# Depthwise convolution of one layer: from two engines to 32-column matmul tiles fed by shifted copies

## The chip, the cores and the metric

The kernel is one program on one core of a Trainium2 chip. The metric is the device time of an execution in microseconds; of the kernel before, three runs gave a median of 3433.88 us (3433.67 to 3441.03).

## The reference

The network is a chain of two blocks: two layers of one kind and four of another, each with a mixer and an MLP, at 256 tokens, model width 1024. Only one of the six mixers is touched, the convolution layer (the second layer of the second block), which runs on 512 columns: 256 latent tokens and 256 context tokens, convolved apart.

```python
def conformer_conv(h, w_pw1, b_pw1, w_dw, b_dw, ln_g, ln_b, w_pw2, b_pw2):
    z = h @ w_pw1 + b_pw1
    a, gt = jnp.split(z, 2, axis=-1)
    u = a * jax.nn.sigmoid(gt)
    u = lax.conv_general_dilated(u, w_dw[:, None, :], window_strides=(1,),
                                 padding=[(CONV_PAD, CONV_PAD)],
                                 dimension_numbers=('NWC', 'WIO', 'NWC'),
                                 feature_group_count=D_MODEL) + b_dw
    u = jax.nn.silu(layer_norm(u, ln_g, ln_b))
    return u @ w_pw2 + b_pw2
```

The convolution has 31 taps, is centred (15 zeros at each side) and depthwise: each of the 1024 channels has its own 31 weights. All is float32.

## The kernel before

Activations lie with channels on partitions: a tensor of width 1024 is eight tiles (`KD`) of 128 partitions by 512 columns (`T2`, two sequences of `S` = 256). Weights stream in slabs of 2 x 128 rows by 512 columns (512 KB) through `raw_t`, four buffers (`NRAW`). ScalarE rounds a slab to its high half (line 1133), VectorE subtracts it to get the low half (line 1788, `cut_lo`), both two slabs (`LEAD`) ahead of TensorE, into three pairs of buffers (`NPAIR`), and TensorE multiplies high by high, low by high and high by low (lines 706 to 708). A product is 4 slabs for 512 output channels, four banks of 512 columns.

Every engine runs its program in the order in which it is written, and waits for semaphores counted in a dry run. `mid={i: ...}` hangs work behind the i-th slab of a product on an engine. SP's order of loads is made by a sort: TensorE's program appends each load in the order of use to `k.order`, and SP issues them sorted by the place of the use that frees their buffer (`free_at`). A slab load waits for the low half of the slab four before it (line 2712).

`conv_layer` has four products of `w_pw1`: value and gate for channel tiles 0 to 3, then value and gate for tiles 4 to 7. ScalarE evacuates the value into `u_pad` (line 1607), 286 columns per sequence with the zeros at both ends, and the gate into `scr_t` (line 1617). The sigmoid is a bound on VectorE (line 2496), three ScalarE passes of 128x2048 (lines 1228 to 1232), and a product on VectorE (`glu`, line 2502).

Then the depthwise convolution is shared. VectorE does tiles 0 to 4 (`depthwise`, lines 2512 and 2516): per tap a multiply-add of 128x512 into `y`; tiles 0 and 1 begin inside the second pair of products. TensorE does tiles 5, 6 and 7 (line 1030): per tap a matmul with a 128x128 diagonal, accumulated in one bank. ScalarE makes the diagonals from the identity, four taps in a buffer of two (line 1629), and adds the bias on evacuation (line 1633).

Behind it the mean over channels is eight matmuls with ones (line 1039), the mean is subtracted (line 2539), then come the norm, the gain, the silu, the split into high and low halves `yh`, and the product with `w_pw2`. `fill`, `mod_add` and `mod_rows` find no work left in this layer: the modulation that they compute had ended in an earlier layer. In this layer TensorE takes a bank in a rotation of seven, each freed by its evacuation.

Line 628 and line 654 are of other stages: products whose left operand has 32 columns, four into the four quarters of one bank.

Of the kernel before, what the change touches and what calls it, by code (L numbers as in the profile page):

```python
# [11 lines left out]
P = 128  # L12
D = 1024
KD = D // P
S = 256
# [17 lines left out]
PADDED = S + 2 * CONV_PAD  # L33
# [8 lines left out]
def spans(sizes):  # L42
    at, out = 0, {}
    for name, n in sizes:
# [10 lines left out]
    ("gla_b_g", 2 * 2 * GLA_HEADS), ("gla_g_head", 2 * 2), ("b_pw1", 2 * KD), ("w_dw", CONV_W * KD), ("b_dw", KD),  # L55
# [6 lines left out]
                   ("pick", 64), ("eps", 1), ("one", 1),  # L62
# [5 lines left out]
def shape_constants():  # L68
# [29 lines left out]
    put("pick", (np.arange(64) == 32)[None, :])  # L98
    put("eps", EPS)
# [216 lines left out]
class Kernel:  # L316


    def __init__(self, nc, io, ctx):
# [45 lines left out]
        self.raw_in, self.bg_in, self.x_in = signals("raw_in", NRAW), signals("bg_in", NBG), signals("x_in", 4)  # L365
        (self.con_in, self.vec_in, self.mem_in, self.ctx_in, self.pool_w_in, self.pool_inv_in, self.sgu_w_in,
# [11 lines left out]
        self.every = [s for s in (*self.raw_in, *self.bg_in, *self.x_in, self.con_in, self.vec_in, self.mem_in,  # L378
# [51 lines left out]
        for g in range(2):  # L430
# [23 lines left out]
                       y=tiles(st, "y", KD, T2), yh=halves(st, "yh", KD, T2),  # L454
                       diag=tiles(st, "diag", 2, 4 * P))
# [126 lines left out]
DW_DVE = ((0, 1), (2, 3), (4,))  # L582
DW_PE = (5, 6, 7)
DW_GROUP = 4
# [15 lines left out]
def tensor_program(k, nc, pe):  # L600
# [416 lines left out]
    def conv_layer(layer):  # L1017
# [5 lines left out]
        for n in DW_PE:  # L1023
            bank = take(("dw", n))
            pe.wait_ge(*k.mix_dve.at(("glu", n // 4)))
            for j0 in range(0, CONV_W, DW_GROUP):
                i = DW_PE.index(n) * -(-CONV_W // DW_GROUP) + j0 // DW_GROUP
                pe.wait_ge(*k.mix_act.at(("diag", i)))
                for j in range(j0, min(j0 + DW_GROUP, CONV_W)):
                    ins = nc.tensor.matmul(bank.rearrange("p (s t) -> p s t", s=2),  # L1030
                                           c["diag"][:, i % 2, (j - j0) * P:(j - j0 + 1) * P],
                                           c["u"][:, n, :, j:j + S], start=(j == 0), stop=(j == CONV_W - 1))
                ins.then_inc(*k.mix_pe.up(("diag", i), *([("dw", n)] if j0 + DW_GROUP >= CONV_W else [])))
            fill(2, ("dw", n))
        bank = take("mean")
        order = (5, 6, 7, 0, 1, 2, 3, 4)
        for i, n in enumerate(order):
            pe.wait_ge(*(k.mix_act if n in DW_PE else k.mix_dve).at(("y", n)))
            ins = nc.tensor.matmul(bank, k.ones, c["y"][:, n, :], start=(i == 0), stop=(i == KD - 1))
# [71 lines left out]
def scalar_program(k, nc, act):  # L1111
# [486 lines left out]
    def conv_layer(layer):  # L1598
# [24 lines left out]
        for n in DW_PE:  # L1623
            for j0 in range(0, CONV_W, DW_GROUP):
                i = DW_PE.index(n) * -(-CONV_W // DW_GROUP) + j0 // DW_GROUP
                if i > 1:
                    act.wait_ge(*k.mix_pe.at(("diag", i - 2)))
                for j in range(j0, min(j0 + DW_GROUP, CONV_W)):
                    ins = nc.scalar.activation(c["diag"][:, i % 2, (j - j0) * P:(j - j0 + 1) * P], k.ident, ACT.Copy,
                                               scale=k.vec("w_dw", j * KD + n))  # L1630
                ins.then_inc(*k.mix_act.up(("diag", i)))
# [142 lines left out]
def vector_program(k, nc, dve):  # L1774
# [711 lines left out]
    def conv_layer(layer):  # L2486
# [18 lines left out]
        def depthwise(chunks, j0, j1):  # L2505
            for j in range(j0, min(j1, CONV_W)):
                for n in chunks:
                    out = c["y"][:, n, :].rearrange("p (s t) -> p s t", s=2)
                    event = ("y", n) if j == CONV_W - 1 else ("dw", n, j)
                    if j == 0:  # L2510
                        dve.wait_ge(*k.mix_dve.at(("glu", n // 4)))
# [337 lines left out]
```

## Time and profile before

| | |
|---|---|
| median of three runs | 3433.88 us |
| the profiled execution's own time | 3435.12 us |
| its span | 3433.6 us |
| mean granted TensorE clock | 0.953 |
| TensorE matmul busy | 3102.7 us (90%) |
| VectorE busy | 2157.3 us (63%) |
| ScalarE busy | 1464.3 us (43%) |

Busy time counts instructions of an engine, a share is of the span. TensorE's time is also told as the clock that it was granted, 1.00 for the full one. A float32 matmul stands as two records of matmul and two of weight load, a product of rounded halves as one. A row of waits says how long an engine was idle before an instruction and which instruction ended that.

### The profile page before, as it was taken

What the parts mean: (1) busy time and instruction counts of PE and PEld (TensorE: products, weight loads), DVE (VectorE), ACT (ScalarE), POOL (GpSimd) and SP (SyncE); (2) the same over time, 40 slices, a digit from 0 to 9 for tenths busy, and PEclk for the clock granted to TensorE, in tenths of its full rate; (3) what the DMA queues carried; (4) which work ended last, traced back from release to release, by engine and by line L of the source; (5) the groups of instructions that cost most, each with busy time, mean ns of one, the idle gap of its engine ahead of it and who ended that gap; (6) DMA issues with size and microseconds to landing.
All of it is one profiled execution on the core that took longest, in us unless ns stands there. A gap on an engine that the chain in (4) does not pass through costs nothing. (4 is left out here: it accounts for less than half of the span.)

```text
span 3433.6 us, 43837 instructions
## 1 busy us (share of the span) xinstructions
PE 3102.7 (90%) x17964; PEld 2561.7 (75%) x17964; DVE 2157.3 (63%) x3270; ACT 1464.3 (43%) x2338; POOL 0.2 (0%) x4
## 2 busy tenths in 40 slices
PE   6899987799997998999997699999978999978899
PEld 6789976688995666888773378887746888755799
DVE  5658766355865556767559466666555757556655
ACT  5446555155645434313243543233553323253544
POOL 0000000000000000000000000000000000000000
PEclk9899989999998998999998799999999999989999
DMA  6455553454553212555420034553102555331464
GB/s 198 130 153 165 169 158 116 160 171 131 180 162 111 68 50 82 167 175 172 154 80 19 10 117 162 172 168 123 61 1 77 164 171 171 117 97 31 125 189 154
DMA packets 226424, 436.09 MB, mean 127 GB/s; under 512 B 14672, under 2 KB 51792, under 8 KB 226224
## 3 DMA queue, kind: packets, MB, share of 16 engines
q1 hardware_dynamic: 223616, 428.83, 39.8%
q10 hardware_dynamic: 2608, 4.46, 0.4%
q8 instruction: 142, 2.33, 0.3%
q14 instruction: 58, 0.48, 0.0%
HBM read 432.19 MB, written 1.05 MB: 126 GB/s over the span
## 5 line engine op out<-in xcount | busy, mean ns | idle before, releaser
L1788 DVE TENSOR_TENSOR wlo_t<-raw_t,whi_t 128x1024 fp32r<-128x1024 f32 (+2 forms) x640 | 753.5, 1187 | 882.6 <-ACT whi_t L1133 881.4
L1133 ACT ACTIVATE whi_t<-raw_t 128x1024 fp32r<-128x1024 f32 (+2 forms) x640 | 652.5, 1027 | 1180.0 <-PE bank L708 1115.6
L706 PE MATMUL bank<-xn_hi,whi_t 128*128 128x256 f32 (+1 forms) x2720 | 920.2, 338 | 90.5 <-DVE xn_lo L2321 34.7
L707 PE MATMUL bank<-xn_lo,whi_t 128*128 128x256 f32 (+1 forms) x2720 | 905.3, 333 | 0.0
L708 PE MATMUL bank<-xn_hi,wlo_t 128*128 128x256 f32 (+1 forms) x2720 | 904.8, 333 | 0.0
L706 PEld LDWEIGHTS bank<-xn_hi,whi_t 128*128 128x128 f32 x2720 | 524.9, 193 | 175.1 <-issue 68.8
L707 PEld LDWEIGHTS bank<-xn_lo,whi_t 128*128 128x128 f32 x2720 | 525.0, 193 | 49.3 <-issue 2.2
L708 PEld LDWEIGHTS bank<-xn_hi,wlo_t 128*128 128x128 f32 x2720 | 524.3, 193 | 48.4
L706 PE MATMUL bank<-mlp_hi,whi_t 128*128 128x512 f32 (+1 forms) x1024 | 373.2, 364 | 0.0
L708 PE MATMUL bank<-mlp_hi,wlo_t 128*128 128x512 f32 (+1 forms) x1024 | 371.4, 363 | 0.0
L707 PE MATMUL bank<-mlp_lo,whi_t 128*128 128x512 f32 (+1 forms) x1024 | 371.3, 363 | 0.0
L1835 DVE SCALAR_TENSOR_TENSOR mod_acc<-bg_t,silu_c,mod_acc 128x1024 f32<-128x1024 f32 x252 | 311.9, 1279 | 0.0
L706 PEld LDWEIGHTS bank<-mlp_hi,whi_t 128*128 128x128 f32 x1024 | 193.2, 189 | 39.9 <-issue 10.1
L708 PEld LDWEIGHTS bank<-mlp_hi,wlo_t 128*128 128x128 f32 x1024 | 193.3, 189 | 30.3
L707 PEld LDWEIGHTS bank<-mlp_lo,whi_t 128*128 128x128 f32 x1024 | 193.3, 189 | 29.6
L2638 DVE TENSOR_TENSOR mlpt<-mlpt 128x1024 f32<-128x1024 f32 (+1 forms) x64 | 69.7, 1089 | 61.7 <-ACT mlpt L1717 61.7
L1717 ACT ACTIVATE mlpt<-bank 128x512 f32<-128x512 f32 (+1 forms) x128 | 69.1, 540 | 85.4 <-DVE mlp_lo L2642 69.4
L700 PE MATMUL bank<-whi_t,xn_hi 128*128 128x512 f32 (+2 forms) x272 | 104.7, 385 | 0.4 <-DVE wlo_t L1788 0.4
L1030 PE MATMUL bank<-u_pad,diag 128*128 128x512 f32 x186 | 86.5, 627 | 19.6 <-DVE u_pad L2502 15.6
L2516 DVE SCALAR_TENSOR_TENSOR y<-u_pad,vec_t,y 128x512 f32<-128x512 f32 x150 | 102.9, 741 | 1.1
L702 PE MATMUL bank<-whi_t,xn_lo 128*128 128x512 f32 (+2 forms) x272 | 103.3, 380 | 0.0
L701 PE MATMUL bank<-wlo_t,xn_hi 128*128 128x512 f32 (+2 forms) x272 | 103.2, 379 | 0.0
(415 smaller groups left out, 4179.5 us busy)
## 6 DMA issues: line engine op xcount, KB each, us to landing
bg_t<-in_w_mod SPq DMA_DIRECT2D x192, 512.0 KB, 3.9
raw_t<-in_w_mlp_in SPq DMA_DIRECT2D x128, 512.0 KB, 4.6
raw_t<-in_w_mlp_out SPq DMA_DIRECT2D x128, 512.0 KB, 4.8
raw_t<-in_ffn_w_up SPq DMA_DIRECT2D x80, 512.0 KB, 4.4
raw_t<-in_gla_w_in SPq DMA_DIRECT2D x48, 512.0 KB, 3.6
raw_t<-in_ffn_w_down SPq DMA_DIRECT2D x44, 512.0 KB, 4.5
raw_t<-in_xattn_wkv SPq DMA_DIRECT2D x32, 512.0 KB, 4.7
raw_t<-in_od_w_in SPq DMA_DIRECT2D x24, 512.0 KB, 4.1
```

The source lines that it names most:

```text
L700: nc.tensor.matmul(out, x_hi, hi[:, kk - k0, :], start=start, stop=False)
L701: nc.tensor.matmul(out, x_hi, lo[:, kk - k0, :], start=False, stop=False)
L702: ins = nc.tensor.matmul(out, x_lo, hi[:, kk - k0, :], start=False, stop=stop)
L706: nc.tensor.matmul(out, hi[:, kk - k0, col], x_hi, start=start, stop=False)
L707: nc.tensor.matmul(out, hi[:, kk - k0, col], x_lo, start=False, stop=False)
L708: ins = nc.tensor.matmul(out, lo[:, kk - k0, col], x_hi, start=False, stop=stop)
L1030: ins = nc.tensor.matmul(bank.rearrange("p (s t) -> p s t", s=2), c["diag"][:, i % 2, (j - j0) * P:(j - j0 + 1) * P], c["u"][:, n, :, j:j ...
L1133: nc.scalar.activation(k.pair[s % NPAIR][0][:, 0:size], k.raw[s % NRAW][:, 0:size], ACT.Copy).then_inc(*k.w_hi.up(s))
L1788: nc.vector.tensor_tensor(lo, k.raw[s % NRAW][:, 0:size], hi.bitcast(F32), ALU.subtract).then_inc(*k.w_lo.up(s))
L1835: ins = nc.vector.scalar_tensor_tensor(out=acc, in0=w, scalar=c, in1=acc, op0=ALU.mult, op1=ALU.add)
L2516: nc.vector.scalar_tensor_tensor(out=out, in0=c["u"][:, n, :, j:j + S], scalar=k.vec("w_dw", j * KD + n), in1=out, op0=ALU.mult, op1=ALU.a ...
L2638: nc.vector.tensor_tensor(t, t, t, ALU.mult).then_inc(*k.mix_dve.up(("mlp square", layer, half, i)))
```

## The change

The whole depthwise convolution goes to TensorE, in another form. A tap index is written as j = 4r + c with r from 0 to 7 and c from 0 to 3 (a 32nd tap is zero). A tile of 128 channels is cut in four strips of 32 channels. For strip i, a buffer of 128 partitions holds four copies of its 32 rows of `u`, copy c shifted by c columns. One matmul then multiplies 128 rows (32 channels, 4 taps) by 512 columns with a left operand of 128x32, four stacked 32x32 diagonals, and lands on partitions 32i to 32i + 31 of the bank. Eight steps r, each reading the buffer 4r columns further, and four strips i make a tile: 32 float32 matmuls instead of 31.

- The copies (`load_strips`) are DMAs from SBUF to SBUF in SP's queue: for two channel tiles 16 DMAs, each of 32 partitions x 2 tiles x 572 elements. There are three buffers; group m (tiles 2m, 2m + 1) waits for `glu` of its half, and the fourth group for tile 1 on TensorE as well. In the sort, the first three groups come behind the load of the second slab of `w_pw2`, and the fourth behind four more slab loads.
- The diagonals of a tile are one VectorE product of 128x1024 (`diagonals`), the identity of 32 by the weights, both broadcast; two buffers. The weights are laid out for it on the host, padded to 32 taps.
- VectorE's `depthwise` and ScalarE's diagonals go. `glu(0)` moves behind the second slab of its product, diagonals 0 and 1 behind the fourth; the other diagonals come after `glu(1)`.
- ScalarE evacuates all eight tiles with the bias. The mean takes them in order 0 to 7.
- `u_pad` has 288 columns per sequence. `y` shares its memory (a tile is written when its copies have been read), and `yh` that of the copies. The constants grow by 32 columns, the vectors by 8.

```diff
--- before.py
+++ after.py
@@ -30,7 +30,9 @@
-PADDED = S + 2 * CONV_PAD
+PADDED = S + 32
+SHIFTED = 2 * PADDED - 4
+STRIP = 32
...
-    ("gla_b_g", 2 * 2 * GLA_HEADS), ("gla_g_head", 2 * 2), ("b_pw1", 2 * KD), ("w_dw", CONV_W * KD), ("b_dw", KD),
+    ("gla_b_g", 2 * 2 * GLA_HEADS), ("gla_g_head", 2 * 2), ("b_pw1", 2 * KD), ("w_dw", 32 * KD), ("b_dw", KD),
+                   ("pick", 64), ("ident32", STRIP), ("eps", 1), ("one", 1),
+    put("ident32", (i[:, None] % STRIP) == np.arange(STRIP)[None, :])
...
+        self.strips_in = signals("strips_in", 3)
...
@@ -451,8 +455,12 @@
         self.cv = dict(u=tile(st, "u_pad", KD * 2 * PADDED).rearrange("p (k s t) -> p k s t", k=KD, s=2),
-                       y=tiles(st, "y", KD, T2), yh=halves(st, "yh", KD, T2),
-                       diag=tiles(st, "diag", 2, 4 * P))
+                       diag=tiles(st, "diag", 2, 32 * STRIP))
+        self.cv["y"] = self.cv["u"].rearrange("p k s t -> p (k s t)")[:, 0:KD * T2].rearrange("p (k t) -> p k t", k=KD)
+        inner = ExitStack()
+        self.cv["strips"] = tile(inner, "strips", 6 * 8 * PADDED).rearrange("p (b n i t) -> p b n i t", b=3, n=2, i=4)
+        inner.close()
+        self.cv["yh"] = halves(st, "yh", KD, T2)
@@ -579,9 +587,6 @@
-DW_DVE = ((0, 1), (2, 3), (4,))
-DW_PE = (5, 6, 7)
-DW_GROUP = 4
@@ -1020,23 +1025,27 @@
         for half in range(2):
             product("conv_w_pw1", ("pa", half), k.xn, ready, T2)
             product("conv_w_pw1", ("pg", half), k.xn, ready, T2)
-        for n in DW_PE:
+        k.conv_slabs = loaded[0] - 1
+        for n in range(KD):
+            if n % 2 == 0:
+                k.order.append(("strips", n // 2))
             bank = take(("dw", n))
-            pe.wait_ge(*k.mix_dve.at(("glu", n // 4)))
-            for j0 in range(0, CONV_W, DW_GROUP):
-                i = DW_PE.index(n) * -(-CONV_W // DW_GROUP) + j0 // DW_GROUP
-                pe.wait_ge(*k.mix_act.at(("diag", i)))
-                for j in range(j0, min(j0 + DW_GROUP, CONV_W)):
-                    ins = nc.tensor.matmul(bank.rearrange("p (s t) -> p s t", s=2),
-                                           c["diag"][:, i % 2, (j - j0) * P:(j - j0 + 1) * P],
-                                           c["u"][:, n, :, j:j + S], start=(j == 0), stop=(j == CONV_W - 1))
-                ins.then_inc(*k.mix_pe.up(("diag", i), *([("dw", n)] if j0 + DW_GROUP >= CONV_W else [])))
-            fill(2, ("dw", n))
+            pe.wait_ge(*k.mix_dve.at(("diag", n)))
+            pe.wait_ge(*k.strips_in[n // 2 % 3].at(n // 2))
+            for r in range(8):
+                for i in range(4):
+                    col = (4 * r + i) * STRIP
+                    strip = c["strips"][:, n // 2 % 3, n % 2, i, :].rearrange("p (s t) -> p s t", s=2)
+                    ins = nc.tensor.matmul(
+                        bank[STRIP * i:STRIP * i + STRIP, :].rearrange("p (s t) -> p s t", s=2),
+                        c["diag"][:, n % 2, col:col + STRIP], strip[:, :, 4 * r:4 * r + S],
+                        start=(r == 0), stop=(r == 7))
+            ins.then_inc(*k.mix_pe.up(("dw", n)))
+            fill(1, ("dw", n))
         bank = take("mean")
-        order = (5, 6, 7, 0, 1, 2, 3, 4)
-        for i, n in enumerate(order):
-            pe.wait_ge(*(k.mix_act if n in DW_PE else k.mix_dve).at(("y", n)))
-            ins = nc.tensor.matmul(bank, k.ones, c["y"][:, n, :], start=(i == 0), stop=(i == KD - 1))
+        for n in range(KD):
+            pe.wait_ge(*k.mix_act.at(("y", n)))
+            ins = nc.tensor.matmul(bank, k.ones, c["y"][:, n, :], start=(n == 0), stop=(n == KD - 1))
         ins.then_inc(*k.mix_pe.up("mean"))
         fill(3, "mean")
         norm("ln", T2)
@@ -1620,15 +1629,7 @@
             product("conv_w_pw1", evac_a)
             product("conv_w_pw1", evac_gate)
             sigmoid(k.scr_t[:, 0:4 * T2], 1.0, k.mix_dve.at(("glu bounded", half)), ("glu", half))
-        for n in DW_PE:
-            for j0 in range(0, CONV_W, DW_GROUP):
-                i = DW_PE.index(n) * -(-CONV_W // DW_GROUP) + j0 // DW_GROUP
-                if i > 1:
-                    act.wait_ge(*k.mix_pe.at(("diag", i - 2)))
-                for j in range(j0, min(j0 + DW_GROUP, CONV_W)):
-                    ins = nc.scalar.activation(c["diag"][:, i % 2, (j - j0) * P:(j - j0 + 1) * P], k.ident, ACT.Copy,
-                                               scale=k.vec("w_dw", j * KD + n))
-                ins.then_inc(*k.mix_act.up(("diag", i)))
+        for n in range(KD):
             act.wait_ge(*k.mix_pe.at(("dw", n)))
             nc.scalar.activation(c["y"][:, n, :], k.banks.of(("dw", n)), ACT.Identity, bias=k.vec("b_dw", n)).then_inc(
                 *k.mix_act.up(("y", n)))
@@ -2502,38 +2503,27 @@
                 ins = nc.vector.tensor_tensor(u, u, k.scr[j].rearrange("p (s t) -> p s t", s=2), ALU.mult)
             ins.then_inc(*k.mix_dve.up(("glu", half)))
 
-        def depthwise(chunks, j0, j1):
-            for j in range(j0, min(j1, CONV_W)):
-                for n in chunks:
-                    out = c["y"][:, n, :].rearrange("p (s t) -> p s t", s=2)
-                    event = ("y", n) if j == CONV_W - 1 else ("dw", n, j)
-                    if j == 0:
-                        dve.wait_ge(*k.mix_dve.at(("glu", n // 4)))
-                        nc.vector.tensor_scalar(out, c["u"][:, n, :, 0:S], k.vec("w_dw", n), k.vec("b_dw", n), ALU.mult,
-                                                ALU.add).then_inc(*k.mix_dve.up(event))
-                    else:
-                        dve.wait_ge(*k.mix_dve.at(("dw", n, j - 1)))
-                        nc.vector.scalar_tensor_tensor(out=out, in0=c["u"][:, n, :, j:j + S],
-                                                       scalar=k.vec("w_dw", j * KD + n), in1=out, op0=ALU.mult,
-                                                       op1=ALU.add).then_inc(*k.mix_dve.up(event))
+        def diagonals(n):
+
+            if n > 1:
+                dve.wait_ge(*k.mix_pe.at(("dw", n - 2)))
+            taps = k.vec("w_dw", 32 * n, 32).unsqueeze(2).to_broadcast([P, 32, STRIP])
+            nc.vector.tensor_tensor(c["diag"][:, n % 2, :].rearrange("p (r c) -> p r c", c=STRIP),
+                                    k.con("ident32").unsqueeze(1).to_broadcast([P, 32, STRIP]), taps,
+                                    ALU.mult).then_inc(*k.mix_dve.up(("diag", n)))
 
         product("conv_w_pw1")
         product("conv_w_pw1")
         glu_bounded(0)
         p = begin_product("conv_w_pw1")
-        group(p, 0, mid={0: lambda: glu(0), 1: lambda: depthwise((0, 1), 0, 3), 2: lambda: depthwise((0, 1), 3, 6),
-                         3: lambda: depthwise((0, 1), 6, 9)})
-        p = begin_product("conv_w_pw1")
-        group(p, 0, mid={i: lambda i=i: depthwise((0, 1), 9 + 3 * i, 12 + 3 * i) for i in range(4)})
+        group(p, 0, mid={1: lambda: glu(0), 3: lambda: (diagonals(0), diagonals(1))})
+        product("conv_w_pw1")
         glu_bounded(1)
-        depthwise((0, 1), 21, 27)
         glu(1)
-        depthwise((0, 1), 27, CONV_W)
-        mod_add(("dw", 5))
-        depthwise((2, 3), 0, CONV_W)
-        mod_add(("dw", 6))
-        depthwise((4,), 0, CONV_W)
-        mod_add(("dw", 7))
+        for n in range(KD):
+            if n + 2 < KD:
+                diagonals(n + 2)
+            mod_add(("dw", n))
         dve.wait_ge(*k.mix_act.at("mean"))
         for n in range(KD):
             nc.vector.tensor_tensor(c["y"][:, n, :], c["y"][:, n, :], k.scr[7], ALU.subtract).then_inc(
@@ -2729,12 +2719,26 @@
             dst = k.bg[i % NBG].rearrange("p k n -> p (k n)")
         nc.sync.dma_start(dst, src).then_inc(*k.bg_in[i % NBG].up(i, by=16))
 
+    def load_strips(m):
+
+        sp.wait_ge(*k.mix_dve.at(("glu", m // 2)))
+        if m >= 3:
+            sp.wait_ge(*k.mix_pe.at(("dw", 2 * (m - 3) + 1)))
+        for i in range(4):
+            src = k.cv["u"][STRIP * i:STRIP * i + STRIP, 2 * m:2 * m + 2].rearrange("p n s t -> p n (s t)")
+            for j in range(4):
+                nc.sync.dma_start(k.cv["strips"][STRIP * j:STRIP * j + STRIP, m % 3, :, i, 0:SHIFTED],
+                                  src[:, :, j:j + SHIFTED]).then_inc(
+                    *k.strips_in[m % 3].up(*([m] if i == j == 3 else []), by=16))
+
     used = {item: at for at, item in enumerate(k.loads)}
     slab_ahead = NRAW + LEAD
 
     def free_at(item):
 
         kind, i = item
+        if kind == "strips":
+            return (used[kind, i - 3], 3) if i >= 3 else (*free_at(("slab", k.conv_slabs + LEAD)), i)
         ahead = slab_ahead if kind == "slab" else NBG
         if i < ahead:
             return (i - ahead, 0)
@@ -2751,6 +2755,8 @@
     for kind, i in sorted(k.loads, key=free_at):
         if kind == "mod":
             load_mod(i)
+        elif kind == "strips":
+            load_strips(i)
         elif i >= NRAW:
             load_slab(i)
     sp.wait_ge(*k.evac_dve.at(("x", ("half", LAYERS2 - 1, 1), KD - 1)))
@@ -2808,9 +2814,11 @@
-                      ("w_dw", "conv_w_dw_2"), ("b_dw", "conv_b_dw_2"), ("ln_g", "conv_ln_g_2"),
+                      ("b_dw", "conv_b_dw_2"), ("ln_g", "conv_ln_g_2"),
+    taps = np.concatenate([a["conv_w_dw_2"].reshape(CONV_W, D), np.zeros((32 - CONV_W, D), np.float32)])
+    put("w_dw", taps.reshape(8, 4, KD, 4, STRIP).transpose(1, 4, 2, 0, 3).reshape(P, -1))
```

## Rows read from the trace of the kernel before

**Rows 1.** The page: engines' busy time, and the depthwise multiply-adds of VectorE.

```profile
PE 3102.7 (90%) x17964; PEld 2561.7 (75%) x17964; DVE 2157.3 (63%) x3270; ACT 1464.3 (43%) x2338; POOL 0.2 (0%) x4
...
L2516 DVE SCALAR_TENSOR_TENSOR y<-u_pad,vec_t,y 128x512 f32<-128x512 f32 x150 | 102.9, 741 | 1.1
```

**Rows 2.** By stretch: length, busy us of each engine, clock, DMA share, GB/s.

```profile
1780.00:1800.00 20.00, 20.00 (x89) 16.41 (x88) 20.00 (x29) 7.15 (x9) 0.00 (x0) 1.00 0.35 106
1800.00:1829.50 29.50, 14.37 (x63) 11.46 (x61) 29.50 (x43) 13.04 (x17) 0.00 (x0) 0.80 0.25 71
```

**Rows 3.** Waits, 1755 to 1990 us: total us, times, longest.

```profile
ACT diag L1629 <- PE bank L1030: 49.6, 18, 8.4
...
DVE y L2539 <- ACT scr_t L1638: 28.2, 1, 28.2
...
PE bank L1030 <- DVE u_pad L2502: 15.6, 1, 15.6
...
PE bank L1030 <- ACT diag L1629: 4.1, 2, 2.0
```

**Rows 4.** Timeline behind the last input product: start, us, instruction, idle before.

```profile
1813.98 0.40 PE L708 MATMUL bank<-xn_hi,wlo_t 128*128 128x512 f32 x1
...
1814.39 0.37 SPq L2712 DMA_DIRECT2D raw_t<-in_conv_w_pw  x1
1814.41 0.69 ACT L1617 ACTIVATE scr_t<-bank,vec_t 128x512 f32<-128x512 f32 x1 [0.69 <-PE bank L708]
1818.25 1.22 DVE L2496 TENSOR_SCALAR scr_t<-scr_t 128x2048 f32<-128x2048 f32 x1
...
1827.35 2.48 DVE L2502 TENSOR_TENSOR u_pad<-u_pad,scr_t 128x512 f32<-128x512 f32 x4
...
1829.93 1.19 PE L1030 MATMUL bank<-u_pad,diag 128*128 128x512 f32 x1 [15.56 <-DVE u_pad L2502]
```

**Rows 5.** Timeline of TensorE: the third depthwise tile and the mean.

```profile
1891.93 28.57 PE L1030 MATMUL bank<-u_pad,diag 128*128 128x512 f32 x62 [2.03 <-ACT diag L1629]
...
1920.34 7.03 PE L1039 MATMUL bank<-y,con_t 128*128 128x512 f32 x16
```

**Rows 6.** Timeline of TensorE at matmuls of 32 columns.

```profile
604.60 1.07 PE L628 MATMUL bank<-bg_t,silu_c 128*32 128x256 f32 x16
...
766.07 0.64 PE L628 MATMUL bank<-bg_t,silu_c 128*32 128x256 f32 x8
...
1410.21 0.40 PE L708 MATMUL bank<-xn_hi,wlo_t 128*128 128x512 f32 x1
1410.54 1.06 PE L654 MATMUL bank<-mod_acc,con_t 128*32 128x512 f32 x8
1411.53 0.50 PE L706 MATMUL bank<-xn_hi,whi_t 128*128 128x512 f32 x1
```

**Rows 7.** Busy time in a stretch of the first GLA layer.

```profile
1174.50:1214.50 40.00, 38.03 (x364) 19.61 (x364) 25.58 (x60) 7.91 (x14) 0.00 (x0) 1.00 0.08 28
```

**Rows 8.** Line 1788: ns min/median/max, first and last start.

```profile
L1788 DVE TENSOR_TENSOR wlo_t<-raw_t,whi_t x8: 1215/1218/1229, 1779.3 to 1813.1; 128x1024 fp32r<-128x1024 f32 x8
```

**Rows 9.** Timelines of ScalarE and VectorE: first half's sigmoid, a later slab.

```profile
1770.46 0.69 ACT L1617 ACTIVATE scr_t<-bank,vec_t 128x512 f32<-128x512 f32 x1 [0.68 <-PE bank L708]
1771.18 1.23 DVE L2496 TENSOR_SCALAR scr_t<-scr_t 128x2048 f32<-128x2048 f32 x1 [3.84 <-ACT scr_t L1617]
...
1776.43 1.92 ACT L1232 ACTIVATE scr_t<-scr_t 128x2048 f32<-128x2048 f32 x1
...
1787.00 1.06 ACT L1133 ACTIVATE whi_t<-raw_t 128x1024 fp32r<-128x1024 f32 x1 [4.43 <-PE bank L708]
```

**Rows 10.** DMAs: GB/s in 0.5 us slices from 0; small loads; first loads.

```profile
GB/s 0 0 0 27 190 213 231 231 270 326 328 305 251 341 329 378 367 370 325 274 336 418 410 410 397 401 426 379 367 360 356 348 346 350 346 348 287 195 244 195
...
raw_t<-in_gla_w_g SPq DMA_DIRECT2D x8, 128.0 KB, 2.1
...
L2744 SPq DMA_DIRECT2D x<-in_xT x4: 445/462/469, 0.7 to 2.2; - x4
```

More of the change, by code:

```diff
@@ L61 @@
 CON, NCON = spans([("ident", P), ("ones", P), ("head_ones", P), ("causal", P), ("upto", P), ("rope_swap", P),
-                   ("pick", 64), ("eps", 1), ("one", 1),
+                   ("pick", 64), ("ident32", STRIP), ("eps", 1), ("one", 1),
                    ("level", P * len(INV_LEVELS)), ("gla_mask", 2 * GLA_C), ("restart", T2), ("cos", S), ("sin", S),
@@ L377, in __init__ @@
             signal(n) for n in ("evac_dve", "norm_dve", "mod_dve", "att_dve", "mix_dve"))
-        self.every = [s for s in (*self.raw_in, *self.bg_in, *self.x_in, self.con_in, self.vec_in, self.mem_in,
+        self.every = [s for s in (*self.raw_in, *self.strips_in, *self.bg_in, *self.x_in, self.con_in, self.vec_in, self.mem_in,
                                   self.ctx_in, self.pool_w_in, self.pool_inv_in, self.sgu_w_in, self.row_in,
```

## The prediction

> **What bounds the kernel now.** I read the page's busy times first [rows 1]: TensorE is busy nine tenths of the span, VectorE under two thirds, so on the whole a stage is worth what TensorE runs or waits in it. Then the stretches of the one convolution layer [rows 2]. TensorE is full with the input products, at a granted clock of 1.00; in the next stretch it is busy for only 14.4 of 29.5 us. From 1829.9 to 1920.3 it runs depthwise matmuls [rows 4, 5]: three channel tiles of eight, while VectorE does the other five beside them, 150 multiply-adds of 0.74 us [rows 1]. The waits of the stretch [rows 3] say who sets the end: VectorE waited 28.2 us for the mean, so its five tiles were done at 1899.9 (1928.0 less 28.2), long before TensorE's three; TensorE waited 15.6 us for the gate (glu, line 2502) and twice for diagonals, 4.1 us in all. So the stage's length is: idle from 1814.2 to 1829.9, three times 28.6 us plus two waits, mean from 1920.34 [rows 4, 5]. Everything behind 1920.34 (mean, norm, last product) hangs on it in series and is not touched. A depthwise matmul with a 128x128 diagonal is two records, 62 records are 28.57 us [rows 5]: that is 31 taps at 0.86 us and 1.9 us lost at the low clock (1.2 GHz) after the 2.0 us wait.
>
> **What TensorE does instead.** Each tile is now 8 steps of 4 matmuls, each of 128 rows by 32 columns into its own 32 partitions of the bank. All is decided by whether four such column tiles run at once. The trace has that form in the modulation's sums: 8 records of 256 columns take 0.64 us, 16 take 1.07 us [rows 6], so 8 more cost 0.43 us. A record of 512 columns on the whole array costs 0.43 us (26.7 / 62 from rows 5), of 256 half of it; eight in series would be 1.7 us. With 512 columns, 8 records (4 matmuls) end 0.99 us after they began, the start of the next product (1410.54 to 1411.53, [rows 6]). Twice 0.43 is 0.86 us for a step of 512 columns; 8 steps are 6.88 us, eight tiles 55.0 us, at the full 2.4 GHz, which TensorE has as it comes out of the products without a gap. Entering and leaving the form costs about 0.1 us (1410.54 against the expected 1410.44). Bounds: no row has 512 such pairs of load and matmul on end. The densest long stretch has 364 pairs in 40 us, 0.110 us each [rows 7]; that would be 56.3 us, +1.3. [...]
>
> The Trainium skill (TensorE: Matmul & The Clock Gate, Part 3, "Measured speedup vs the span model") lists 3.07x for four row tiles and 2.38x for three column tiles. By 3.07x a tile would be 27.5 / 3.07 = 9.0 us and the stage 16.7 us longer, 3401 us. The step from 8 to 16 records in this trace speaks for a full four times; 9.0 us stays a rival below.
>
> **When it may begin.** It needs diagonals 0 and 1, and the shifted copies for tiles 0 and 1. The diagonal is one VectorE product of 128x1024, priced as the weights' split at 1.22 us [rows 8]. VectorE has lost 150 multiply-adds of 0.74 us and is free: the split of the product's fourth slab needs ScalarE's half, done at 1788.1 (1787.00 + 1.06, [rows 9]), so with VectorE free it ends at about 1789.4, and both diagonals are done by 1792. glu(0) moves behind one split, to 1781.7 to 1784.2; nobody needs it sooner. The copies stand in SP's queue behind the load of the second slab of pw2, which waits for that same split: it is issued at 1789.5, and the copies of tiles 0 to 3 from 1789.9 on. Behind them in SP's queue stand the copies of tiles 4 and 5, waiting for glu(1), then four slab loads for pw2 (the last was issued at 1814.39 [rows 4] and all are used only behind mean and norm, after 1920, so their delay is free), then the last copies, which need depthwise tile 1 done as well.
>
> glu(1) comes earlier too. In the first half VectorE's bound follows the last evacuation's start by 0.72 us and ScalarE ends its three passes 7.9 us after it (1770.46, 1771.18, 1776.43 + 1.92, [rows 9]); in the second half VectorE was late (1818.25 after 1814.41). Free now, glu(1) runs 1822.4 to 1824.9 instead of 1827.35 to 1829.8 [rows 4]. Diagonal 2 follows at 1826.1, needed at 1828.1.
>
> **What the copies cost.** One group serves two tiles: 16 DMAs of 32 partitions x 2 x 572 x 4 B = 146 KB, 2.34 MB together. SP takes 0.46 us for an issue of the nearest kind [rows 10], so 7.4 us a group; the data is the question, since the trace has no copy from SBUF to SBUF and none of 32 partitions. Call the data time of a group G. Fast end: the best slices of the start carry about 400 GB/s over 128 partitions, G = 5.9, so issue sets 7.4. Slow end: a lone 128 KB load lands in 2.1 us [rows 10]; one after the other that is 2.2 us per copy, G = 35. Nearest are the first loads of the kernel, 256 KB each, four on end: the slices 2.0 to 4.0 us carry 190, 213, 231 and 231 GB/s, mean 216, G = 10.8, which I take. First bytes come 1 us after an issue (27 GB/s in the slice before 2.0).
>
> Against need: TensorE starts tile 0 at 1814.3 and wants a new group every 13.8 us: 1814.3, 1828.1, 1841.8, 1855.6. Groups 0 and 1 stream from 1791, landing at 1802 and 1813. Group 2 streams from 1826 to 1837: 5 us to spare. Then the four slabs, 2.1 MB at about 370 GB/s (slices from 6.5 us on), 5.7 us, and group 3 lands at 1826 + 2G + 5.7 = 1853.3: 2.3 us to spare. G may be 12.0 before TensorE waits at all.
>
> The Trainium skill (SBUF — State Buffer, "Door 1: The DMA port swizzle") says a transfer over 32 partitions uses 8 of 16 ports, 189 GB/s at 1 MiB, and that two transfers do not combine; G would be 12.4, a wait of 0.9 us, an estimate from that page. No row here shows it, but it is the rule that speaks against this change, for smaller copies may be worse.
>
> **The sum.** Depthwise 1814.3 + 55.0 = 1869.3, 0.1 to leave the form, mean's first matmul at 1869.4 instead of 1920.3: -50.9. The mean reads tile 7 last, 6 us after its start; ScalarE has evacuated it (0.69 us) by then. Evacuations grow from 3 to 8, but ScalarE lost 93 diagonals and each hides under the next tile; if one were late, a bank would still be free, seven in rotation. The y tiles lie on u now, but each is written after its copies are consumed. Constants grow by 20 KB: +0.1 at the start. Sum -50.8. The profiled execution took 3435.12 us (span 3433.6), 1.2 over the median of 3433.88; -50.8 gives 3384.3 from it and 3383.1 from the median. I say **3385**, rounded up since every remaining unknown of it adds.
>
> **Rivals.**
> *Copies somewhat slow.* G above 12: at 14 (167 GB/s) group 3 lands at 1859.7, TensorE waits 4.1 us and loses about 1.9 more at the low clock as after the 2.0 us wait of before: 3390. At 18 (130 GB/s) group 2 is late by 2.2 us and group 3, landing 1867.7, by 7.8; with clock the depthwise ends at 1883.4: 3399. At 23.4 (100 GB/s) groups stand in line from the start, end about 1906: 3421. For: half as many partitions and small DMAs; against: nothing but the 216 GB/s of full-height loads.
> *Copies one after the other, slower than before.* If each DMA waits for the one before to land, G = 35, the queue runs 1790 + 4 x 35 + 5.7 = 1936, plus 13.8 of matmuls and 2 of clock: 1952, +31, 3466 us. It decides from G = 27.2 (1.7 us per copy), where 1790 + 4G + 5.7 + 15.8 is 1920.3. Against it: the kernel's four first loads, which stand on end in the same queue, carry 216 GB/s, and loads that wait for each other would carry 131 KB per 2.1 us, 62 GB/s.
> *Column tiles less than four at once.* At 9.0 us a tile, 3401; wholly one after the other, 27.5 us a tile, 220 us, +114, 3549. Against: rows 6.
> *It does not do what it says* (SP's order delays a slab that TensorE needs, or a tile waits for VectorE): the slabs of pw1 all stand before the copies, so 3385 to 3390.
>
> **Chances.** Forecast, 3382 to 3388: 0.56. Copies somewhat slow, 3388 to 3421: 0.26, two thirds of it under 3405. In series: 0.06. Column tiles slower: 0.07, of which 0.01 wholly in series. Not as said: 0.05. Range 3381 to 3405. About 0.2%, 7 us, is what a measurement can tell from none; only the in-series cases and a sliver of the slow ones lie at or above 3427: faster 0.90, same 0.02, slower 0.08.
>
> **What would show it.** The profile after should have about 512 matmul records on the depthwise line, a tile every 6.9 us, starting at 1814.3; diagonals of 1.2 us on VectorE; copies issued from 1789.9 and 1825, landing within 2.3 us of issue when unqueued; no wait of TensorE for them and PEclk at 1.00 from 1780 to 1927. A TensorE wait for the copies before tiles 4 or 6 is the first rival, a spacing of 2 us between landings the second, a tile of 9 us the third. The forecast is wrong if the mean starts after 1875.

## The result, and the profile after

The changed kernel takes 3406.4 us (median of 4 runs, 3400.6 to 3410.2) against 3436.7 us for the kernel before beside it (4 runs, 3433.7 to 3441.0): a ratio of 0.9913, 95% interval 0.9898 to 0.9927. It is faster, by 30 us where 50 were forecast, and it lies 1.4 us above the upper end of the range. The profiled execution of the changed kernel is the longest of its four (3410.2 us), so the profiles below differ by less than the medians.

From the page of the changed kernel (the answer to [rows 1]): busy us of each engine, share of the span, instructions.

```profile
span 3408.9 us, 44325 instructions
PE 3096.8 (91%) x18290; PEld 2551.5 (75%) x18290; DVE 2062.3 (60%) x3123; ACT 1438.7 (42%) x2250; POOL 0.2 (0%) x4
```

VectorE lost 95 us of work. TensorE lost only 6, although its depthwise matmuls fell from three times 28.6 us [rows 5] to 55.3: 30 us less there, so 24 more elsewhere. First the stage itself. Waits of 1780 to 1960 us, the same columns as [rows 3]:

```profile
ACT u_pad L1634 <- PE bank L1039: 45.2, 7, 8.8
...
DVE diag L2511 <- PE bank L1039: 24.9, 5, 5.6
...
PE bank L711 <- DVE yh_lo L2553: 11.2, 2, 9.7
```

TensorE waits no more for the gate or for a diagonal: ScalarE and VectorE wait for it. Groups of PE instructions from 1825 to 1893 us (busy us, mean ns of one, idle before and what ended it):

```profile
L1039 PE MATMUL bank<-strips,diag 128*32 128x512 f32 x512 | 55.3, 592 | 2.5 <-DMA strips<-u_pad 2.5
...
L1048 PE MATMUL bank<-u_pad,con_t 128*128 128x512 f32 x16 | 7.1, 599 | 0.0
```

By stretch (the columns of [rows 2]) the clock is at its high level throughout, and the copies, with four slab loads among them, fill the DMA engines up to the wait:

```profile
1825.00:1852.00 27.00, 27.00 (x253) 8.22 (x256) 7.31 (x8) 8.46 (x7) 0.00 (x0) 1.00 0.52 128
1852.00:1866.00 14.00, 14.00 (x136) 4.16 (x128) 2.45 (x2) 1.38 (x2) 0.00 (x0) 1.00 0.98 232
1866.00:1890.00 24.00, 21.41 (x148) 7.86 (x144) 1.23 (x1) 2.15 (x4) 0.00 (x0) 1.00 0.02 6
```

The timelines show when: last gate evacuation, bound, sigmoid, gate (answers to [rows 4]), then TensorE's last two depthwise tiles and the mean (answer to [rows 5]).

```profile
1825.11 0.69 ACT L1626 ACTIVATE scr_t<-bank,vec_t 128x512 f32<-128x512 f32 x1 [0.72 <-PE bank L713]
...
1825.83 1.23 DVE L2497 TENSOR_SCALAR scr_t<-scr_t 128x2048 f32<-128x2048 f32 x1 [3.96 <-ACT scr_t L1626]
...
1831.07 1.91 ACT L1241 ACTIVATE scr_t<-scr_t 128x2048 f32<-128x2048 f32 x1
...
1833.01 2.49 DVE L2503 TENSOR_TENSOR u_pad<-u_pad,scr_t 128x512 f32<-128x512 f32 x4 [5.95 <-ACT scr_t L1241]
...
1868.88 13.94 PE L1039 MATMUL bank<-strips,diag 128*32 128x512 f32 x128 [2.47 <-DMA strips<-u_pad]
...
1882.75 7.13 PE L1048 MATMUL bank<-u_pad,con_t 128*128 128x512 f32 x16
```

The depthwise stage runs from 1825.0 to 1882.7: 57.7 us, that is 55.2 of matmuls and 2.5 of waiting before the seventh tile. The forecast had it at 55.1. But it had it begin at 1814.3, where the kernel before ends its input products [rows 4], and here those products end 10.7 us later (last evacuation 1825.11 instead of 1814.41). A second loss of that size stands behind the stage: from the evacuation of the mean to the end the kernel before takes 1506.2 us, the changed one 1519.0. So the profile's account is +10.7 ahead, -48.2 in the stage (1825.11 to 1889.92 instead of 1814.41 to 1927.40), +12.8 behind: -24.7 in the span. Nearly all that is missing was lost in parts of the kernel that the diff does not touch.

What is slower there is seen in a product's matmuls themselves. One line of the weight products in 60 us of the same MLP product, before and after (count; ns least, median, most; first and last start). It issues every third matmul.

```profile
L706 PE MATMUL bank<-xn_hi,whi_t x86: 388/392/496, 1560.0 to 1619.5; 128*128 128x512 f32 x86
```

```profile
L711 PE MATMUL bank<-xn_hi,whi_t x85: 392/397/497, 1559.7 to 1619.9; 128*128 128x512 f32 x85
```

Before, 59.5 us over 85 steps are 0.700 us for three matmuls; after, 60.2 over 84 are 0.717. That is 2.4% more, 0.0167 us a triple. There are 1,152 such triples of 128x512 with the normalised input as moving operand, so 19 us in all, while TensorE waits for nothing. Medians of the starts from one matmul to the next are 0.229 and 0.234 us. The MLPs' second products, whose moving operand is another tile, keep 0.227 us in both traces; that tile moves along with the slabs and lies a multiple of 256 bytes behind them in both kernels.

The diff adds 32 columns to the constants and 8 to the vectors, 160 bytes a partition. These two tiles are allocated behind the input x and the normalised input xn, and ahead of everything else. So xn stays at byte 17,536 of its partition, and the rounded weight slabs, which are the matmuls' other operand, move from byte 77,120 to 77,280. What may count is the distance of these two operands. It is 59,584 bytes before and 59,744 after, which leaves 192 and 96 against a multiple of 256.

### The profile page after: what moved, and what is told of

The parts are those of the page before. It is cut to its first block and busy times, and to the rows that moved or that the text cites. A ratio compares the mean times of both kernels' runs of the same rounds, so it can differ in the third digit from the quotient of the medians.

```text
span 3408.9 us, 44325 instructions
## 1 busy us (share of the span) xinstructions
PE 3096.8 (91%) x18290; PEld 2551.5 (75%) x18290; DVE 2062.3 (60%) x3123; ACT 1438.7 (42%) x2250; POOL 0.2 (0%) x4
## 5 line engine op out<-in xcount | busy, mean ns | idle before, releaser
L711 PE MATMUL bank<-xn_hi,whi_t 128*128 128x256 f32 (+1 forms) x2720 | 929.6, 342 | 88.2 <-DVE xn_lo L2322 34.3
L711 PEld LDWEIGHTS bank<-mlp_hi,whi_t 128*128 128x128 f32 x1024 | 193.2, 189 | 39.9 <-issue 10.1
L711 PE MATMUL bank<-hid_hi,whi_t 128*128 128x256 f32 x352 | 100.0, 284 | 3.0 <-DVE wlo_t L1789 3.0
L712 PE MATMUL bank<-hid_lo,whi_t 128*128 128x256 f32 x352 | 99.6, 283 | 0.0
```

The lines of the kernel that those rows point to most:

```text
L711: nc.tensor.matmul(out, hi[:, kk - k0, col], x_hi, start=start, stop=False)
L712: nc.tensor.matmul(out, hi[:, kk - k0, col], x_lo, start=False, stop=False)
```

## The experiments

**E1 to E4: only the placement.** Each adds one unused tile behind the vectors, in the kernel before (E1) or in the changed one (E2 to E4):

```
-        self.vec_t = tile(ctx, "vec_t", NVEC)
+        self.vec_t = tile(ctx, "vec_t", NVEC); tile(ctx, "pad_t", 40)
```

with 40, 24, 40 and 88 columns.

> The kernel before with 40 unused fp32 columns (160 bytes a partition) put behind the vectors, so that weight slabs, scratch and every stage tile lie 160 bytes higher, as they do in the changed kernel; the normalised input stays where it was. No instruction is added or changed. Theory A (placement): the changed kernel's products that read the normalised input run one 128x512 matmul each 0.2343 us instead of 0.2289 because of this shift alone. Some 3,470 such matmuls x 0.0054 us = 19 us, a little more with the 256-column products: 3453 to 3460 us, and the 0.2343 us cadence in this trace. Theory B (the slower products come from what the change added: 64 copies on SP's queue, more semaphores, a busier memory): nothing here changes, 3437 us and 0.2289 us. Theory C (chance between two executions): 3437 us within 0.2%.

Measured 3453.7 us (5 runs, 3452.8 to 3457.5) against 3436.6, ratio 1.0056, interval 1.0042 to 1.0070. The kernel before loses 17 us by an empty tile of 160 bytes. Its triple is 59.5 us over 83 steps, 0.717 us, as in the changed kernel:

```profile
L706 PE MATMUL bank<-xn_hi,whi_t x84: 392/397/497, 1559.9 to 1619.4; 128*128 128x512 f32 x84
```

Its last gate evacuation stands at 1823.49, 9.1 us behind the kernel before. Theories B and C fall.

> The changed kernel with 24 unused fp32 columns (96 bytes) behind the vectors: weight slabs, scratch and stage tiles lie 256 bytes above where the kernel before has them. Theory A (placement, with a period of 256 bytes or less): the 128x512 matmuls of the normalised input are back at 0.229 us, and the time is 3406 - 19 to 22 = 3384 to 3388 us. If the period is 512 bytes or more the cadence may be any value, and the time between 3378 and 3410. Theory B and C: 3406 us, 0.2343 us.

> The changed kernel with 40 unused columns (160 bytes): slabs and stage tiles 320 bytes above where the kernel before has them, which puts the weight slabs at the same place within 128, 256 and 512 bytes as the normalised input. The MLP's second products, whose moving and stationary operands already lie alike, show 0.2267 us in both traces. Theory A': what counts is how the two operands lie to each other, and alike is best: 0.2267 us, 3,470 x 0.0076 = 26 us below the changed kernel, 3378 to 3382 us. Theory A without that: 0.229 us and 3384 to 3388 us. Theory B and C: 3406 us.

> The changed kernel with 88 unused columns (352 bytes): slabs and stage tiles exactly 512 bytes above where the kernel before has them. Theory A with any period up to 512 bytes: cadence 0.229 us and 3384 to 3388 us, the surest of the three pads. Theory B and C: 3406 us, 0.2343 us.

Measured 3390.5 (ratio 0.9869, interval 0.9855 to 0.9882), 3375.9 (0.9830, 0.9817 to 0.9844) and 3388.5 us (0.9863, 0.9849 to 0.9876). The change itself is the same in all three. The sure pad, E4, gives what placement had cost: 17.9 us. E3 is the best and its triple, 59.7 us over 86 steps, is 0.694 us:

```profile
L711 PE MATMUL bank<-xn_hi,whi_t x87: 389/389/499, 1560.0 to 1619.7; 128*128 128x512 f32 x87
```

Alike is best for 512 columns, as A' said. For 256 columns it is not: their median spacing is 0.120 us in E3 against 0.118 in E2, E4 and the kernel before. This should take back a part of E3's gain; no run shows how much.

**E10 and E11: the distance or the place, and what the kernel before could have had.** E10 puts the 160 bytes ahead of x, so that xn moves along with the slabs; E11 is E1 with 16 columns instead of 40.

> The kernel before with the 160 bytes of E1 put in front of the input and the normalised input instead of behind them: the slabs lie at exactly the addresses they have in E1 and in the changed kernel, and the normalised input moves with them. Theory (the distance of the two operands decides): 0.229 us a matmul and 3437 us, as the kernel before. Rival (the place of the slabs or of the stage tiles themselves decides): 0.2343 us and 3454 us, as E1.

> The kernel before with 16 unused columns (64 bytes) behind the vectors: the weight slabs lie a multiple of 256 bytes (233 x 256) above the normalised input. Theory: 0.2267 us a 128x512 matmul instead of 0.229, which is worth some 3,470 x 0.0022 = 8 us, plus the projections that have the slab as their moving operand (816 of them, 0.233 to 0.227 us, 5 us), less what the 128x256 matmuls lose (0.1178 to 0.1199 us, some 4,500, of which much lies beside other work): 3424 to 3430 us. Rival: no change, 3437 us.

Measured 3435.8 us (10 runs; ratio 0.9994, 0.9985 to 1.0003) and 3426.5 us (8 runs; 0.9972, 0.9962 to 0.9982). E10 has the slabs at E1's addresses and none of E1's loss; so the distance decides, not the place:

```profile
L706 PE MATMUL bank<-xn_hi,whi_t x86: 388/388/503, 1559.8 to 1619.4; 128*128 128x512 f32 x86
```

E11 came out at the middle of its expectation: an empty tile of 64 bytes is worth 10 us to the kernel before.

**E5: the last four slab loads behind all copies.** On top of E3:

```
         if kind == "strips":
-            return (used[kind, i - 3], 3) if i >= 3 else (*free_at(("slab", k.conv_slabs + LEAD)), i)
+            return (*free_at(("slab", k.conv_slabs + LEAD)), i)
```

> E3 (the changed kernel with 160 bytes of padding) with one line of SyncE's order changed: the fourth group of copies is issued directly behind the third, ahead of the four slab loads of 0.5 MB each that stood between them (2.2 us of issue, 2 MB of data). Theory: in E3 the matrix engine waits between the sixth and the seventh tile (4.3 us from start to start of their halves instead of 3.43 in E3, 6.1 in the changed kernel) because the fourth group is issued at 1838.0 and lands last; with the slabs behind it it lands some 8 us sooner and the wait goes: 3376 - 0.9 = 3375 us, all tiles 6.87 us apart. Rival: the group is bound by its own issue (0.6 to 0.79 us a copy) and the wait for the buffers' last reader, and nothing changes: a wait of 0.9 us stays.

Measured 3376.0 us (5 runs, 3374.1 to 3383.0; 0.9825, 0.9812 to 0.9839). In the trace the wait is gone, all eight tiles follow without a gap, and the mean follows 55.1 us behind their start:

```profile
1805.74 55.14 PE L1039 MATMUL bank<-strips,diag 128*32 128x512 f32 x512
1860.81 7.13 PE L1048 MATMUL bank<-u_pad,con_t 128*128 128x512 f32 x16
```

The theory holds for the wait, which was 0.7 us in E3. As a time it can't be seen: the medians of E3 and E5 are 0.2 us apart.

**E6: half the bytes in as many copies.** On top of E3:

```
...
-            src = k.cv["u"][STRIP * i:STRIP * i + STRIP, 2 * m:2 * m + 2].rearrange("p n s t -> p n (s t)")
+            src = k.cv["u"][STRIP * i:STRIP * i + STRIP, 2 * m:2 * m + 1].rearrange("p n s t -> p n (s t)")
...
```

> E3 with each copy carrying the first channel tile of its pair alone: 64 copies as before, 71.5 KB each instead of 143. The odd tiles' matmuls read the even tile's strips (work left out: half of the shifted data). Theory A: a group of 16 is bound by issuing it on SyncE; the copies of a group stay 0.60 to 0.65 us apart (9.7 to 10.1 us a group) and the first group (11.7 us) and the fourth (12.1 us) come down to about 10 us. Theory B: a group is bound by the data (2.3 MB at about 215 GB/s, my forecast): issue falls to 5.4 to 7.4 us a group (the forecast's 0.46 us a copy). Either way the wait before the seventh tile goes and the time is 3375 us in one look, within what one look tells.

Measured 3377.1 us, a single run of a kernel that leaves out half of the shifted data. The copies' line, changed kernel first, then E6 (ns of an issue, first and last start; then us from issue to landing):

```profile
L2730 SPq DMA_DIRECT2D strips<-u_pad x64: 585/604/1402, 1799.8 to 1861.1; - x64
...
DMA to landing us min/median/max: 2.5/3.5/8.4
```

```profile
L2730 SPq DMA_DIRECT2D strips<-u_pad x64: 507/591/1297, 1782.5 to 1840.2; - x64
...
DMA to landing us min/median/max: 2.0/2.1/7.6
```

With half the bytes an issue still takes 0.59 us. From first to last issue the four groups take 10.1, 9.5, 9.4 and 9.8 us, where E3 has 11.7, 9.9, 9.7 and 12.1. Theory A holds for the issue: with half the bytes a group still costs what SyncE needs to issue 16 DMAs. But with all the bytes the data is hardly faster. The third group's stretch (columns of [rows 2]), in E3 and then in E6:

```profile
1826.00:1835.00 9.00, 9.00 (x88) 2.73 (x84) 1.23 (x1) 0.69 (x1) 0.00 (x0) 1.00 0.94 215
```

```profile
1818.00:1827.00 9.00, 9.00 (x88) 2.73 (x84) 1.69 (x2) 0.69 (x1) 0.00 (x0) 1.00 0.47 114
```

In E3 the DMA engines are 94% busy at 215 GB/s, in E6 47% at 114. So in the real copies both limits lie close together, and the bytes show where slab loads share the engines: the fourth group's last copy lands 6.1 us after its issue starts in E3 and 2.7 in E6, and with that the wait is gone.

**E7: one column tile of four.** On top of E3, `for i in range(4)` becomes `for i in range(1)` around the depthwise matmul, which leaves out three quarters of the convolution.

> E3 with only the first of four 32-channel column tiles computed in each depthwise tile: 8 matmuls a tile instead of 32 (three quarters of the convolution left out; copies and diagonals all there). Theory A (four column tiles run fully beside each other, 6.87 us a tile is what one of them takes alone): the tile still takes 6.8 to 6.9 us and the kernel stays at 3376 us. Theory B (they share something, so that one alone is quicker): a quarter of the tile's time if in series (1.7 us), 3.4 us if two at a time; then the diagonals (1.23 us each, three or four a tile in flight) and the copies set the stage, and it ends some 20 us sooner.

```profile
L1039 PE MATMUL bank<-strips,diag 128*32 128x512 f32 x128 | 55.3, 592 | 0.7 <-DMA strips<-u_pad 0.7
```

A quarter of the records and the same 55.3 us (3377.5 us in a single run); its tiles, too, are evacuated 6.87 us apart. Theory A: a tile takes what one column tile takes alone, and the other three cost nothing. The Trainium skill (TensorE: Matmul & The Clock Gate, Part 3, "Measured speedup vs the span model") gives 2.38x for three column tiles; this run shows 4.0x for four.

**E8 and E9: two of the eight tiles back on VectorE.** Both have E5's order. VectorE does tile 0 in the gaps of the second half's input products and tile 7 behind the second gate, TensorE tiles 1 to 6. Of the y tiles only the last still lies on u (on u's first tile), and the first and the last group copy one tile:

```
+DW_DVE, DW_PE, DW_GAP = (0, 7), (1, 2, 3, 4, 5, 6), 3520
...
-        for n in range(KD):
-            if n % 2 == 0:
+        for n in DW_PE:
+            if n % 2 == 0 or n == 1:
                 k.order.append(("strips", n // 2))
...
+        group(p, 0, mid={i: lambda i=i: depthwise(0, 8 + 5 * i, 13 + 5 * i) for i in range(4)})
         glu_bounded(1)
+        depthwise(0, 28, CONV_W)
         glu(1)
-        for n in range(KD):
-            if n + 2 < KD:
+        for n in DW_PE:
+            if n + 2 in DW_PE:
                 diagonals(n + 2)
+            depthwise(7, 7 * (n - 1), 7 * n)
             mod_add(("dw", n))
```

The 62 per-channel taps that this needs lengthen the vectors by 248 bytes. E8 pads with 2 columns, E9 with 34.

> E5 with two of the eight channel tiles given back to VectorE: tile 0 in the gaps of the second half's input products (31 taps of 0.79 us), tile 7 behind the second gate product (24.4 us with 31 taps, besides three diagonals of 1.23 us), the matrix engine keeps tiles 1 to 6. The first and the last group of copies carry one tile each. The weight slabs lie as in E3 within 128 bytes. Expected: the matrix engine does tiles 1 to 3 in 20.6 us from the end of the input products, waits 2 to 4 us for the third group of copies (issued from the second gated product, 10.5 us behind that end, 9.7 us of issue and some 3 us to land), then tiles 4 to 6 in 20.6 us: 44 us instead of 55, VectorE done with tile 7 some 38 us behind the same point. 3375 - 10.5 = 3364 us. Rival: VectorE falls behind in the input products (4 taps of 0.79 us and 1.19 us of splitting a slab against 5.4 us) or in the tail, so that it sets the mean: 3370 to 3380 us.

Measured 3387.6 us (0.9855, 0.9841 to 0.9868): 24 us off the forecast, the miss of this series, although the stage did what it should:

```profile
L1041 PE MATMUL bank<-strips,diag 128*32 128x512 f32 x384 | 41.6, 593 | 2.8 <-DMA strips<-u_pad 2.8
```

I had placed the slabs right to within 128 bytes only. The triple is 0.712 us (59.8 us over 84 steps):

```profile
L713 PE MATMUL bank<-xn_hi,whi_t x85: 390/393/505, 1560.0 to 1619.8; 128*128 128x512 f32 x85
```

> E8 with 34 columns of padding instead of 2. In E8 the depthwise stage did what was expected (44.1 us instead of 55), but the weight slabs lay 60,032 bytes above the normalised input, 128 more than a multiple of 256, and its 128x512 matmuls took 0.232 us; with distances of 0 against a multiple of 256 (E3) they took 0.2267, with 192 (before, E2, E4) 0.229, with 96 (the changed kernel, E1) 0.2343. Here the distance is 60,160 = 235 x 256. Theory (the distance within 256 bytes decides): 0.2267 us again and 3376 - 10 = 3366 us. Rival (a period of 512 bytes, or something else about the place): 0.229 to 0.234 us and 3374 to 3390 us.

Measured **3364.6 us** (5 runs, 3363.8 to 3370.9; ratio 0.9794, 0.9781 to 0.9808), the best of all: 42 us below the changed kernel, 72 below the kernel before. Its triple is 57.7 us over 83 steps, 0.695 us:

```profile
L713 PE MATMUL bank<-xn_hi,whi_t x84: 389/389/499, 1559.8 to 1617.5; 128*128 128x512 f32 x84
```

and its waits show that the six tiles are bound by TensorE and the issue of one group of copies (groups of PE from the last input product to the mean):

```profile
L1041 PE MATMUL bank<-strips,diag 128*32 128x512 f32 x384 | 43.3, 611 | 2.8 <-DMA strips<-u_pad 2.8
```

E9's matmuls take 1.7 us more than E8's 41.6. The wait for the copies is 2.8 us in both, but behind it the granted clock stays at 1.00 in E8 and falls in E9 (start and end, length, PE busy and count, clock, DMA share, GB/s):

```profile
1831.40:1838.30 6.90, 6.88 (x52) 0.76 0.42 100
```

VectorE is done with tile 7 ahead of TensorE's last tile. From E9's waits, 1780 to 1960 us:

```profile
DVE u_pad L2549 <- ACT scr_t L1641: 12.4, 1, 12.4
```

The two series side by side (distance of the slabs from xn against a multiple of 256 bytes; median start to start of 128x512 matmuls on xn in the MLP products, worked out from the traces; time):

| | distance | us a matmul | time, us |
|---|---|---|---|
| before, E10 | 192 | 0.229 | 3436.6, 3435.8 |
| E1 (before) | 96 | 0.234 | 3453.7 |
| E11 (before) | 0 | 0.227 | 3426.5 |
| changed kernel | 96 | 0.234 | 3406.4 |
| E2, E4 | 192 | 0.229 | 3390.5, 3388.5 |
| E3 | 0 | 0.227 | 3375.9 |
| E8 (six tiles) | 128 | 0.232 | 3387.6 |
| E9 (six tiles) | 0 | 0.227 | 3364.6 |

E2's distance is 448 bytes against a multiple of 512, the kernel before's 192, and both give 0.229; E9's is 256 and E3's 0, and both give 0.227; 128 differs from 0 (E8). So, as far as these distances show, the pattern repeats with 256 bytes, and not with 128.

**What is left.** E4, placed as the kernel before, is the forecast's own case: 3388.5 us against 3385. From the mean's evacuation to the end, with the same 7356 matmuls (start and end, length, PE busy and count, the other engines, clock, DMA share, GB/s), the kernel before and E4:

```profile
1927.40:3433.60 1506.20, 1369.90 (x7356) 1112.52 (x7356) 938.75 (x1337) 606.20 (x974) 0.00 (x0) 0.96 0.38 120
```

```profile
1875.56:3387.00 1511.44, 1374.71 (x7356) 1115.99 (x7356) 938.38 (x1337) 606.34 (x974) 0.00 (x0) 0.95 0.38 120
```

E4 is 5.2 us longer there, at equal cadence and a lower mean clock. Half of it comes in one stretch, the attention of the grouped layer, over which E4's matmuls fall from 1.5 to 4.0 us behind. It is the same work, 51 us apart (PE busy and count, clock, DMA share, GB/s; before, then E4):

```profile
2452.00:2500.00 48.00, 39.37 (x292) 0.96 0.16 51
```

```profile
2401.00:2449.00 48.00, 39.55 (x279) 0.93 0.18 55
```

Summed from the traces, the granted clock stood at the low level (1.2 GHz) for 131 us behind the mean in the kernel before, for 141 in E4; ten more at half speed are the 5 us. It is no work of the change: E10, the kernel before with other addresses, has 135 there and E11 146. Nor is it steady: E9 has 129 and E3 126. Why a gap in TensorE's work costs one such stretch more in one run than in another stays open.

## Why the prediction was wrong, by its own steps

**Right: the start, in relative time.** The bound comes 0.72 us behind the last evacuation and the gate 7.9 us behind it (1833.01 less 1825.11), both as worked out from [rows 9]. The diagonals take 1.23 us for the 1.22 of [rows 8], and TensorE goes over from the input products without a gap.

**Right: the tile.** 6.88 us forecast from [rows 6], 6.87 measured, clock 1.00. The bound from [rows 7], 0.110 us a pair, did not bind. The rival of slower column tiles is out, by E7 too.

**Near in size, in part by luck: the copies.** G was forecast at 10.8 us a group, set by the data. From first to last issue the groups take 10.0 to 12.0 us. I read 0.46 us an issue from loads over 128 partitions [rows 10], and an issue of these copies takes 0.60, 0.79 on average in the last group; by E6 that alone makes 9.5 us a group, with the data close behind (90 and 92% of the DMA engines at 213 and 207 GB/s in 1813 to 1823 and 1837 to 1846 us). The term that was too small is the four slab loads, 5.7 us at 370 GB/s: with them and group 3 on the engines, these stood at 98% and carried 232 GB/s; E5, which takes them out of the way, has no wait. So group 3 came late, as the first rival had it in kind: its last copy landed 7.6 us after its issue started, where the other groups' took 3.0 to 3.7. It cost 2.5 us; the forecast had 2.3 us to spare. The clock loss that the rival put behind such a wait did not come here (it came in E9).

**Wrong: "Constants grow by 20 KB: +0.1 at the start", and that everything behind 1920.34 "is not touched".** This is the step that failed. I priced 40 columns as bytes to load and did not ask what moves when a tile ahead of the others grows. In its place stands 17.9 us by E4 against the changed kernel, and 17.1 by E1 against the kernel before. That is more than eight tenths of the 21.4 us by which the time missed 3385. A hint stood in the trace of before: 0.227 us for one product's matmuls and 0.229 for another's of equal shape, a difference that I didn't follow up. Of the remaining 3.5 us, 1.1 are the wait for group 3 as E4 has it (two evacuations 8.0 instead of 6.87 us apart); the clock behind the mean (5.2 us in E4's profile) is larger than the rest and differs from run to run, and the kernel before, from whose 3433.88 us the forecast started, has 3436.7 beside the result.

**The rivals.** Copies in series, slower column tiles, a slab delayed: none occurred. The time fell among those that I had given to slow copies (3388 to 3421), just beyond the range, by a mechanism that no rival named; that it fell there is chance. The forecast's own sign came true, a mean that starts after 1875 (it starts at 1882.75). Its other sign, a wait for copies before the seventh tile, pointed at the first rival, which explains 2.5 us and not the rest.

The Trainium skill (TensorE: Matmul & The Clock Gate, Part 2, "Step-by-step: what each phase is for") says that the streaming operand and the weight load have SBUF read ports of their own, and that loading the next weights takes no bandwidth from the running matmul. By that no distance of the two tiles would matter; E1 against E10 shows 18 us between them, so the measurement decides. That the two reads get in each other's way is an explanation which these runs allow and do not show.

## What to carry to other kernels

Before a tile is made longer, look at what is allocated behind it, and after any change of layout compare the start-to-start time of matmuls that the change did not touch. If it moved, try an empty tile before any other explanation; for 128x512 products like these, try first to place the weights a multiple of 256 bytes from the moving operand, the best of the four distances measured here. Count DMAs by their issue time on the queue's engine, measured on copies of the same shape, look at the busy share of the DMA engines as well, and put what is needed last last in that queue. Column tiles of 32 ran four at once for the price of one, but when they fill TensorE, an engine that they freed can take a tile back.

## What the runs showed of the hardware

- With 128x512 matmuls back to back, 128x128 weights loaded for each, the distance of the two operands within 256 bytes moves the spacing: 0.227 us at 0, 0.229 at 192, 0.232 at 128, 0.234 at 96. With 256 columns 0 is not the best (0.120 against 0.118 us at 192).
- Four 128x32 column tiles with 512 fp32 columns take 6.87 us for 8 steps, and one of them alone takes 6.87 us as well.
- A copy from 32 to 32 partitions within SBUF takes SyncE 0.59 us to issue with 71.5 KB and 0.60 with 143 KB, and lands 2.1 and 3.3 us later (medians of E6 and E3). In a group of the larger ones the DMA engines are 94% busy at 215 GB/s (E3).
- After TensorE waits of 2.5 us (changed kernel) and 2.8 us (E8) the granted clock stayed at 1.00; after one of 2.8 us in E9 it was 0.76 over the next 6.9 us.
